# First head of the second attention kind projected inside the last ten blocks of the first kind, and first scores issued ahead of the first filler projections

**Trace summary.** One profiled execution on the slowest core, in us unless ns is written; L12 is line 12 of the kernel. 1 busy time (PEld: TensorE's weight loads), 2 busy tenths in 40 slices (PEclk: granted clock), 3 DMA queues, 4 the chain that ended last, 5 costly groups with the idle time before them and its releaser, 6 DMA issues. The chain is left out here.

```text
span 3122.6 us, 38123 instructions
## 1 busy us (share of the span) xinstructions
PE 2964.3 (95%) x14814; PEld 2391.4 (77%) x14814; DVE 1415.3 (45%) x2138; ACT 1150.0 (37%) x1588; POOL 737.0 (24%) x396
## 2 busy tenths in 40 slices
PE   8897999899999999999999999979899999999988
PEld 6665766588877788877888887867777888878766
DVE  4366044311155423344434334355543556555776
ACT  4354144322156612232222222243432455325543
POOL 2100100022221222221114422111222333123452
PEclk9999999899999999999999999999999999899989
DMA  3110210122211223231111111125233111223343
GB/s 138 43 41 1 74 35 24 23 59 65 67 51 45 64 64 102 78 80 47 40 40 47 60 47 47 40 81 91 52 108 108 41 35 28 108 48 97 129 147 110
DMA packets 250124, 203.63 MB, mean 65 GB/s; under 512 B 38452, under 2 KB 219140, under 8 KB 249996
## 3 DMA queue, kind: packets, MB, share of 16 engines
q1 hardware_dynamic: 247820, 200.84, 22.0%
q10 hardware_dynamic: 2176, 1.05, 0.1%
HBM read 174.69 MB, written 27.16 MB: 65 GB/s over the span
## 5 line engine op out<-in xcount | busy, mean ns | idle before, releaser
L144 POOL TENSOR_TENSOR w_low<-w_raw,w_high 128x1024 fp32r<-128x1024 f32 (+1 forms) x180 | 416.4, 2314 | 1718.4 <-ACT w_high L137 1715.3
L137 ACT ACTIVATE w_high<-w_raw 128x1024 fp32r<-128x1024 f32 (+1 forms) x180 | 179.8, 999 | 432.9 <-PE mix_banks L162 303.6
L162 PE MATMUL ffn_banks<-act_high,w_high 128*128 128x512 f32 x704 | 274.9, 390 | 4.0 <-POOLq L111 4.0
L162 PE MATMUL ffn_banks<-act_low,w_high 128*128 128x512 f32 x704 | 274.6, 390 | 0.0
L162 PE MATMUL ffn_banks<-act_high,w_low 128*128 128x512 f32 x704 | 274.4, 390 | 0.0
L162 PE MATMUL mix_banks<-act_high,w_high 128*128 128x512 f32 x640 | 253.0, 395 | 2.4 <-POOLq L111 2.4
L162 PE MATMUL mix_banks<-act_high,w_low 128*128 128x512 f32 x640 | 249.8, 390 | 0.0
L162 PE MATMUL mix_banks<-act_low,w_high 128*128 128x512 f32 x640 | 249.6, 390 | 0.0
L1799 PE MATMUL ffn_banks<-v_high,f_high 128*128 128x512 f32 x352 | 141.4, 402 | 18.2 <-DVE x L1981 9.8
L162 PEld LDWEIGHTS ffn_banks<-act_high,w_high 128*128 128x128 f32 x704 | 132.5, 188 | 31.9 <-POOLq L111 4.4
L162 PEld LDWEIGHTS ffn_banks<-act_low,w_high 128*128 128x128 f32 x704 | 132.6, 188 | 27.7
(11 more groups left out here) (642 smaller groups left out, 6961.4 us busy)
## 6 DMA issues: line engine op xcount, KB each, us to landing
w_raw<-in_w_in SPq DMA_DIRECT2D x106, 512.0 KB, 4.1
w_raw<-in_ffn_up SPq DMA_DIRECT2D x44, 512.0 KB, 3.9
w_raw<-in_w_out SPq DMA_DIRECT2D x24, 512.0 KB, 3.7
v_raw<-in_ffn_down SPq DMA_DIRECT2D x11, 1024.0 KB, 5.0
decay<-acum_rows SPq DMA_DIRECT2D x16, 512.0 KB, 3.5
exp_c<-exp_acum_rows SPq DMA_DIRECT2D x16, 512.0 KB, 4.8
x_ring<-in_x SPq DMA_DIRECT2D x8, 512.0 KB, 10.5
m_part<-gate SPq DMA_DIRECT2D x8, 512.0 KB
```

The lines of the kernel that those rows point to most:

```text
L137: act.activation(self.high[slot][:, 0:nk, :], self.raw[slot][:, 0:nk, :], ACT.Copy).then_inc(self.s("high", slot), 1)
L144: pool.tensor_tensor(self.low[slot][:, 0:nk, :], self.raw[slot][:, 0:nk, :], self.high[slot][:, 0:nk, :].bitcast(F32), ALU.subtract).then_ ...
L162: last = pe.matmul(out[:, h, :] if not halves else out[h], w[slot][:, k, :], x[:, k, cols], start=(n == 0), stop=(n == 3 * nk - 1))
```

**Timings so far.**

- median of 3 runs: 3126.27 us (3125.48 to 3130.81)
- the profiled execution's own time: 3124.35 us
- its span: 3122.6 us
- TensorE matmul busy: 2964.3 us (95%)
- TensorE weight load busy (overlaps): 2391.4 us (77%)
- VectorE / ScalarE / GpSimd busy: 1415.3 (45%) / 1150.0 (37%) / 737.0 us (24%)
- mean granted TensorE clock: 0.975 of full

**Reference program.**

```python
(x_rnn, g_rnn, dq, dk, dv, fq, fk, fv, f_logit, gates) = jnp.split(h @ w_in[l], IN_SPLITS, axis=-1)

# "diff": 4 heads, two softmaxes of 64 channels each, combined, value width 128
sc = einsum('bqhcd,bkhcd->bchqk', qb, k) * scale + bias
p = softmax(where(dist >= 0, sc, -inf)); w = p[:, 0] - lam * p[:, 1]
o_diff = einsum('bhqk,bkhd->bqhd', w, v)
y_diff = rmsnorm(o_diff, diff_subln_g[l]) * (1.0 - lam_init)

# "fox": 8 heads of 64 channels (here 4 pairs), decay by a cumulated log forget gate
sc = einsum('bqhd,bkhd->bhqk', qb, k) * scale + decay
p = softmax(where(dist >= 0, sc, -inf))
o_fox = einsum('bhqk,bkhd->bqhd', p, v)
```

**Patch.** Fox's head 0 is now projected in the diff stage. Diff's loops over weight tiles go on to a fifth pair of tiles (Q and K of fox's head 0), and the last ten steps of diff get 12, 12, 12, 12, 8, 8, 8, 8, 8 and 8 of its 96 filler matmuls, the last eight behind the last product with the values. Q and K of that head go to an address that both stages share (`core.first_q`, `core.first_k`). Fox leaves out the two projections at its start and goes from the value projection to its first scores. As the second weight slot is in use to the end of diff, only one value tile of fox is loaded and split ahead; fox loads the other three itself. In both stages the first scores stand ahead of the first filler projections: before, 24 filler matmuls and then two blocks of scores; now scores, 8 fillers, scores, 16 fillers. ScalarE takes the first filler projection after the exponentials of the first two blocks.

```diff
-    T0 = 0 if v_ready else 2
+    T0 = 0 if diff else 1
+    H0 = 0 if diff else 1
+    last_head = NH if diff else NH - 1
...
+    last_counts = (12, 12, 12, 12, 8, 8, 8, 8, 8, 8)
+
     def projecting(j):
 
         at = j + 2 + NB
         H, g = at // NB, at % NB // 2
-        return (H, g, j % 2) if H < NH else None
+        if H < NH:
+            return H, g, j % 2 * 12, 12
+        if not diff:
+            return None
+        n = j - (last_step + 1 - len(last_counts))
+        done = sum(last_counts[:n])
+        return NH, done // (3 * KD), done % (3 * KD), last_counts[n]
+
+    head_columns = lambda slot, h: (follow or (q_at, k_at))[slot] if h == NH else (q_at, k_at)[slot] + h * P
...
-        W = WeightTiles(core, ctx, sem, KD)
-        WV = WeightTiles(core, ctx, sem, 2, HALF)
-        nxt = Ahead(core, sem, ahead, W, (NH + T0, NH + T0))
+        ready = True if diff else (True, False)
+        W = WeightTiles(core, ctx, sem, KD, ready=ready)
+        WV = WeightTiles(core, ctx, sem, 2, HALF, ready=ready)
+        nxt = Ahead(core, sem, ahead, W, (last_head + 1 + T0, last_head + 1 + T0))
...
-                for t in () if v_ready else (2, 3):
+                def values_tile(t):
                     WV.load(sp, t % 2, t // 2, w_in[t * 2 * P:(t + 1) * 2 * P, v_at:v_at + HALF])
+
+                if not diff:
+                    values_tile(1)
+                    values_tile(2)
...
-                for t in () if v_ready else (2, 3):
+                for t in () if diff else (1, 2, 3):
                     WV.split_low(pool, t % 2, t // 2)
...
-                if not v_ready:
-                    pe.wait_ge(sem("v_act"), 1)
-                    pe.wait_ge(sem("v_dve"), 1)
-                project(0, T0, pS[0])
-                if not v_ready:
+                if diff:
+                    project(0, T0, pS[0])
+                    project(1, T0, pS[1])
+                else:
                     pe.wait_ge(sem("v_act"), 2)
                     pe.wait_ge(sem("v_dve"), 2)
-                project(1, T0, pS[1])
-                if not v_ready:
+                    pe.wait_ge(sem("mask16"), 2)
+                scores(0)
+                if not diff:
                     pe.wait_ge(sem("v_act"), 4)
                     pe.wait_ge(sem("v_dve"), 4)
-                project_ahead(1, 0, 0, 3 * KD)
-                if not diff:
-                    pe.wait_ge(sem("mask16"), 2)
-                scores(0)
+                project_ahead(1, 0, 0, 8)
                 scores(1)
+                project_ahead(1, 0, 8, 3 * KD - 8)
                 turned(0)
                 for j, (h, i) in enumerate(steps):
                     if j + 2 <= last_step:
                         scores(j + 2)
                     ahead_now = projecting(j)
-                    before = 4 if i == 0 and h else 8
                     if ahead_now:
-                        H, g, part_of = ahead_now
-                        project_ahead(H, g, part_of * 12, before)
+                        H, g, first, count = ahead_now
+                        before = 0 if j == last_step else 4 if i == 0 and h else 8
+                        if before:
+                            project_ahead(H, g, first, before)
                     values(j)
                     if diff and i == 0 and h:
                         turn_out(h - 1)
-                    if ahead_now:
-                        project_ahead(H, g, part_of * 12 + before, 12 - before)
+                    if ahead_now and count > before:
+                        project_ahead(H, g, first + before, count - before)
                     if j < last_step:
                         turned(j + 1)
...
-                W.split_high(act, 0, T0)
-                W.split_high(act, 1, T0)
-                for b in () if v_ready else range(0, NB, 2):
+                if not diff:
+                    W.split_high(act, 0, 1 + T0)
+                for b in () if diff else range(0, NB, 2):
...
-                take_projection(0, 0, pS[0][:, 0, :])
-                take_projection(0, 1, pS[0][:, 1, :])
-                split_tile(0, 1)
-                take_projection(0, 2, pS[1][:, 0, :])
-                take_projection(0, 3, pS[1][:, 1, :])
-                take_projection(1, 0, pP[:, :])
                 if diff:
+                    take_projection(0, 0, pS[0][:, 0, :])
+                    take_projection(0, 1, pS[0][:, 1, :])
+                    split_tile(0, 1)
+                    take_projection(0, 2, pS[1][:, 0, :])
+                    take_projection(0, 3, pS[1][:, 1, :])
                     act.wait_ge(sem("gain_scaled"), 1)
                 exps(0)
                 exps(1)
+                take_projection(1, 0, pP[:, :])
                 evacuate(0)
...
-        stage_attention(core, "diff", DQ, DK, DV, 0, value_tiles(FV), v_ready=True)
+        stage_attention(core, "diff", DQ, DK, DV, 0, value_tiles(FV)[:1], follow=(FQ, FK))
```

More of the change, by code:

```diff
@@ L87, in __init__ @@
     def __init__(self, core, ctx, sem, nk, width=P, name="w", slots=2, ready=True, place=None):
-        self.sem, self.nk, self.width, self.name, self.slots, self.ready = sem, nk, width, name, slots, ready
+        self.sem, self.nk, self.width, self.name, self.slots = sem, nk, width, name, slots
+        self.ready = ready if isinstance(ready, tuple) else (ready,) * slots
         if name == "w":
@@ L100, in s, with given @@
         return self.sem(f"{self.name}_{what}{slot}")
-    def given(self, turn):
-        return self.ready and isinstance(turn, int) and turn == 0
+    def given(self, slot, turn):
+        return self.ready[slot] and isinstance(turn, int) and turn == 0
     def open_pool(self, pool, late=None):
         for slot in range(self.slots):
-            pool.sem_inc(self.s("raw_free", slot), 1 + (self.ready and slot != late))
-            if self.ready and slot != late:
+            pool.sem_inc(self.s("raw_free", slot), 1 + (self.ready[slot] and slot != late))
+            if self.ready[slot] and slot != late:
                 pool.sem_inc(self.s("low", slot), 1)
@@ L124, in load @@
         nk = nk or self.nk
-        if self.given(turn):
+        if self.given(slot, turn):
             return
@@ L132, in split_high @@
         nk = nk or self.nk
-        if self.given(turn):
+        if self.given(slot, turn):
             return
-        act.wait_ge(self.s("loaded", slot), (turn + (1 - self.ready)) * 16)
+        act.wait_ge(self.s("loaded", slot), (turn + (1 - self.ready[slot])) * 16)
         act.wait_ge(self.s("used", slot), turn + 1)
@@ L140, in split_low @@
         nk = nk or self.nk
-        if self.given(turn):
+        if self.given(slot, turn):
             return
-        pool.wait_ge(self.s("high", slot), turn + (1 - self.ready))
+        pool.wait_ge(self.s("high", slot), turn + (1 - self.ready[slot]))
         pool.tensor_tensor(self.low[slot][:, 0:nk, :], self.raw[slot][:, 0:nk, :], self.high[slot][:, 0:nk, :].bitcast(F32),
@@ L1123, in _, with stage_attention @@
                 dve.tensor_tensor_scan(c[:, :], f[:, :], z[:, :], 0.0, ALU.mult, ALU.add).then_inc(sem("c"), 1)
-def stage_attention(core, kind, q_at, k_at, v_at, y0, ahead, v_ready=False):
+def stage_attention(core, kind, q_at, k_at, v_at, y0, ahead, follow=None):
     nc, io = core.nc, core.io
@@ L1162, in stage_attention @@
             sbuf(core, ctx, "v_end", [P, SEQ])
-        W = WeightTiles(core, ctx, sem, KD)
-        WV = WeightTiles(core, ctx, sem, 2, HALF)
-        nxt = Ahead(core, sem, ahead, W, (NH + T0, NH + T0))
+        ready = True if diff else (True, False)
[3 more added lines that the diff above has]
+        if diff:
+            bias = [[sbuf(core, ctx, "bias0", [P, SEQ])]]
         spare = lambda name, chunk: core.nc.alloc_sbuf_tensor_at(f"{name}_{kind}", [P, SEQ], F32, offset=core.yh_at + 4 * SEQ * chunk)
-        Q = [sbuf(core, ctx, f"q{s}", [P, SEQ]) for s in range(2)]
-        K = [sbuf(core, ctx, f"k{s}", [P, SEQ]) for s in range(2)]
+        sbuf(core, ctx, "first_place", [P, 2, SEQ])
+        Q, K = [core.first_q, sbuf(core, ctx, "q1", [P, SEQ])], [core.first_k, sbuf(core, ctx, "k1", [P, SEQ])]
         V = core.values[kind]
         if diff:
-            bias = [[sbuf(core, ctx, f"bias{s}", [P, SEQ])] for s in range(2)]
+            bias.append([sbuf(core, ctx, "bias1", [P, SEQ])])
         else:
@@ L1211, in tile @@
                 def tile(slot, h):
-                    W.load(sp, slot, h + T0, w_in[:, (q_at, k_at)[slot] + h * P:(q_at, k_at)[slot] + (h + 1) * P])
+                    W.load(sp, slot, h + T0, w_in[:, head_columns(slot, h):head_columns(slot, h) + P])
                 def tables(h):
@@ L1223, in tables @@
                             sp.dma_start(bias[h % 2][c][:, :], core.neg_c[2 * h + c, :].partition_broadcast(P)).then_inc(sem(f"bias{h % 2}"), 16)
-                tile(0, 0)
-                tile(1, 0)
+                if diff:
+                    tile(0, 0)
+                    tile(1, 0)
```

(52 more changed lines are left out.)

**Forecast.** TensorE was taken to bound the kernel mostly, but the VectorE and ScalarE chain diff's last ten steps. Gains of about 13 (move), 3 and 4 us (starts), less 2 (waits), sum to about 18 us: 3108 us, range 3101 to 3117.

**Outcome.** Change in run time: -1.0%.

The kernel after takes 3094.07 us (median of 4 runs, 3091.75 to 3096.66) against 3125.88 us before (4 runs): a ratio of 0.9895, 95% interval 0.9878 to 0.9912, or 31.8 us less. The profiled execution has a span of 3091.8 us against 3122.6 us and a mean granted clock of 0.981 against 0.975.

The account below looks back on a forecast made before the run.

Parts of the forecast that it names:

- the terms for the two starts: Scores ahead of the first fillers: 3 us back at diff's start and 4 us at fox's start.
- the price of the moved projections: Diff's tail: 21.8 us of matmuls from fox's start return, 50 us becoming some 58.5; the move gains about 13 us.
- the 3 us for the stage's end: End of diff: about 3 us more, on top of about 55.5 us for the filled tail.
- 2 us for new waits: Deduction of 2 us for a value tile loaded late in fox and ScalarE's later take of the first filler.
- The strongest way to the other side: Diff's tail stretches by the full 21.8 us, late value tile stalls fox 5 us: 3128 us; no separate chance given.

**Why the prediction was wrong in size.**

**What the change did.** The kernel became 31.8 us faster (3125.88 to 3094.07 us, ratio 0.9895, 0.9878 to 0.9912) because TensorE's matmuls were put into time in which it had waited, and because the low clock in and behind these waits went with them. The largest part is fox's start: from the end of the value projection to the first product with the values 41.36 us became 11.65 us. The 96 matmuls of fox's first head are gone from there (21.8 us), and with them or with the new order nearly 6 us of waits and a stretch of low clock. The same 96 matmuls lengthened diff's last ten steps, its tail, by only 8.0 us. With 88 of these 96 left out, the kernel took 3086.57 us, 7.5 us less and not 20.

**Wrong, the step that failed: the terms for the two starts.** The prediction gave 3 us for putting the first scores ahead of the first fillers in diff, and 4 us in fox. It read 4.5 us of idle at diff's start and 5.4 + 0.8 us at fox's, named the clocks of 0.92 and 0.90 beside them, and then took back about two thirds of the idle time and nothing for the clock. Measured were 6.4 us at diff's start (40.90 to 34.48 us), and at fox's start 29.7 us, which is 7.9 us beyond the 21.8 us of matmuls. The first scores now start the chain of reduction, exponentials and combination earlier, and 24 filler matmuls, 5.4 us, run under a chain for which TensorE had waited 4.0 us in diff and 3.5 us in fox; so that whole wait went and not a part. The other waits went too: 0.8 us for the copy of K at each start, and 1.7 us ahead of the projection that left fox. The low clock of some 3.4 us behind the longest wait went as well, which is worth about 1.7 us at each start by an estimate from the distance of the matmuls (0.43 us there, 0.23 us at full clock); both starts after have a clock of 1.00. With the new order alone, and fox's first head left in fox, the kernel took 3115.63 us; diff's start lost 6.35 us and fox's start 6.28 us. With the move alone the kernel took 3108.47 us; diff's start took 40.55 us, nearly as before, and fox's start had waits of 2.8, 1.0 and 0.7 us and a clock of 0.84. The order on TensorE, ScalarE's later take of the first filler projection and the dropped wait for the copy of K were changed together, and no run tells their shares.

**Right in its sum, by luck: the price of the moved projections.** The prediction took 21.8 us out of fox and charged diff's tail 8.5 us, 5.5 in the steps and 3 at the stage's end, for a gain of 13 us. Measured were 8.0 us in the steps and 0.1 us at the end. That the matmuls, at 0.227 us each, run in good part in idle time and at a better clock was right: idle time of 11.8 us fell to 3.5 us, and a mean clock of 0.88 rose to 1.00. But the parts were off and cancelled: 6.6% of the filled tail stayed idle and not the 3.8% that the prediction took over from the steps before it, the clock gave back 3.7 us and not 2, and the 3 us for the stage's end did not come.

**Wrong: 2 us for new waits.** The prediction deducted them for a value tile that is loaded late in fox and for ScalarE's later take of the first filler projection. Neither came. TensorE was busy for all of the 45.23 us of the value projection, and the trace shows no wait for ScalarE's take at either start.

**Missed: 3 us in fox's last ten steps.** These are the steps from the 23rd to the 32nd product with the values. Their instructions are unchanged, yet they took 49.70 us before and 46.67 us after; profiled again, 49.71 and 46.69 us. The mean granted clock was 0.83 before and 0.96 after, between the two levels of 1.2 and 2.4 GHz (0.5 and 1.0 of full). In eight profiles of six kernels with the same instructions there, the time goes with the clock: 46.6 to 46.7 us at 0.96, 47.1 and 47.5 us at 0.93, 47.65 us at 0.89, 49.7 us at 0.83. With eight matmuls added to the kernel after, so that all of fox starts 1.8 us later, it was the 47.65 us; but that is one execution whose clock had differed before the added matmuls too, so a shift of the start is not shown to be the reason. Why the kernel before gets 0.83 there stays open.

**The strongest way to the other side** was that the tail would stretch by the fillers' whole 21.8 us. It was tested directly and is out: leaving out 20 us of them gave back 7.5 us.

The sum with measured terms: 21.8 - 8.0 from the move, 6.4 and 7.9 from the starts, 0.9 from small differences between, 3.0 from fox's last steps, and nothing for new waits, makes 32 us, against 13 + 3 + 4 - 2 = 18 us forecast. Half of the 0.9 us lies among diff's steps with fillers and is chance: these took 127.81 and 127.34 us in the two profiles of the kernel before, and 127.35 and 127.77 us in the two of the kernel after.

**What to carry to other kernels.**

When independent work can be put under a chain of waits and is longer than the waits, a first estimate of the gain is the whole idle time of that place, and what the rows show of a lower clock in and behind it; taking two thirds of the one and nothing of the other was the largest error here (7 us for 14.3). At the start of a stage, issue first what starts the longest chain through the other engines, and the independent matmuls behind it. What work costs that is moved into a stage with idle time can be estimated from the idle share of the same steps when they are filled, and from the low clock that may go; here this gave the right size, but the filled tail stayed idle for 6.6% where steps filled before had 3.8%. When two partial changes add up to the whole, compare them stretch by stretch, as a stretch that both share can make the sums agree.

**What the hardware showed that was not expected.**

The clock of a stretch with many waits can repeat from execution to execution and differ between kernels with the same instructions: in fox's last steps two profiles of the kernel before and two of the kernel after agreed within 0.02 us and to the hundredth of the clock (0.83 and 0.83, 0.96 and 0.96), while six kernels lay from 46.6 to 49.7 us. In another stretch, from 170 to 190 us, the two profiles of the kernel before had 0.91 and 1.00. The Trainium skill, TensorE: Matmul & The Clock Gate, section Part 1: The HAM clock gate, says that the number of matmuls that run at the low clock at a kernel's start varies from run to run of the same kernel. The stretch from 170 to 190 us, though far from a kernel's start, varied in its clock too; fox's last steps did not, in two profiles of each kernel.

By the mean clocks of 0.83 and 0.96 the low level lasted about 16.9 us in fox's last steps before (49.70 times 0.17, times 2) and about 3.7 us after, and the steps took 3.0 us more before. The Trainium skill, TensorE: Matmul & The Clock Gate, section Terms, puts the price of the low clock at half of the time spent at it; an estimate by that rule is a difference of 6.6 us. The trace shows less, since part of the low clock fell on time in which TensorE waited for others: its matmuls were busy for 4.8 us more (38.76 against 33.99 us), and its idle time was 1.7 us less (10.9 against 12.7 us).

Behind the attention stages, where no instruction differs between these kernels, the profiled executions took from 2519.1 us (the move alone) to 2530.2 us (the new order alone), at mean clocks of 0.98 and 0.97. A change in one stage can thus show some 5 us more or less in the total than in its own stage. That may be why the two parts come to 27 us in the medians (9.9 + 17.1 us) where the whole has 31.8 us; it is not shown, as the profiled run of the move alone is also the fastest of its four (3101.22 to 3111.04 us).
